# Trunk of a hybrid S5, attention and expert network on one core: the router's counts, the first expert's rows, the last down product, the last scatter and the last norm re-ordered

## The diff under test

It has six parts.

1. The last norm (two ScalarE square and root steps, two VectorE scalings, two stores) is issued by each engine ahead of its branch to a second pass, and once more inside the branch.
2. The last expert's last down block is computed by column halves: all of bank 4, then all of bank 5, and ScalarE and VectorE turn each half into `ye_hi` and `ye_lo`. The last scatter takes the halves in the same order.
3. The router's counts come from two products instead of five; the totals for the branch come from two further products in another bank, signalled apart.
4. The first expert's gathered rows are split into hi and lo by halves, each with its own signal, and VectorE does one of its four weight splits behind them rather than ahead.
5. Two runs of identity transposes are shorter (16 to 6 ahead of the counts, 18 to 10 behind the first gather).
6. New ones are put ahead of the state-space impulses (9), ahead of the last down block (24), and around the last scatter (5 and 2).

The diff, without the lines that only declare semaphores:

```diff
--- before.py
+++ after.py
@@ -671,19 +673,26 @@
 
             load_first_of_pass(0)
             load_pass(0)
+            sp.wait_ge(gather_ps, E)
+            sp.dma_start(final_gain[:, :], final_norm_g.unsqueeze(0).to_broadcast([P, D])).then_inc(const_in, 16)
+
+            def store(n):
+
+                if n:
+                    sp.wait_ge(out_done, 16 * TC)
+                for c in range(TC):
+                    sp.wait_ge(final_ready, TC * n + c + 1)
+                    sp.dma_start(out[0, c * P:(c + 1) * P, :], xn[:, c, :]).then_inc(out_done, 16)
+
+            store(0)
             sp.wait_ge(routed, 1)
             n_pass = sp.value_load(passes_i[0:1, 0:1], min_val=1, max_val=2)
             with sp.If(n_pass > 1):
                 load_first_of_pass(1)
                 load_pass(1)
-                sp.wait_ge(gather_ps, 2 * E)
-            sp.wait_ge(gather_ps, E)
-            sp.dma_start(final_gain[:, :], final_norm_g.unsqueeze(0).to_broadcast([P, D])).then_inc(const_in, 16)
-            for c in range(TC):
-                sp.wait_ge(final_ready, c + 1)
-                sp.dma_start(out[0, c * P:(c + 1) * P, :], xn[:, c, :]).then_inc(out_done, 16)
+                store(1)
+                sp.wait_ge(out_done, 2 * 16 * TC)
             sp.wait_ge(out_done, 16 * TC)
-
 
 
 
@@ -1097,6 +1106,13 @@
             act_e.wait_ge(top_diff, 1)
             activation(rt[:, :, 4, 0], rt[:, :, 3, 0], ACT.Exp).then_inc(top_exp, 1)
 
+            def first_gathered(n):
+
+                act_e.wait_ge(gather_ps, E * n + 1)
+                for k in range(2):
+                    activation(xeT_hi[:, 4 * k:4 * k + 4, :], bank(6 + k).rearrange("p (dc s) -> p dc s", dc=4),
+                               ACT.Copy).then_inc((first_hi, xeT_hi_ready)[k], 1)
+
             def gathered(n):
 
                 act_e.wait_ge(gather_ps, n)
@@ -1115,6 +1131,17 @@
                 m = DOWNS[at.block]
                 activation(turned_hi[:, 0:m, :].rearrange("p m s -> p (m s)"), bank(6, 2)[:, 0:m * P],
                            ACT.Copy).then_inc(turned_hi_ready, 1)
+
+            def last_out(at):
+
+                act_e.wait_ge(slot_gate_sb, E * (at.n + 1))
+                for k in range(2):
+                    if k == 0:
+                        act_e.wait_ge(half_ps, at.n + 1)
+                    else:
+                        act_e.wait_ge(part_used, at.parts(STAGE))
+                    activation(ye_hi[:, k * HALF:(k + 1) * HALF], bank(4 + k), ACT.Copy, scale=slot_gate[:, :]
+                               ).then_inc((half_hi, ye_hi_ready)[k], 1)
 
             def expert_out(at):
 
@@ -1171,7 +1198,7 @@
 
             def moe_pass(n):
                 first = Stage(n, 0, 0)
-                gathered(E * n + 1)
+                first_gathered(n)
                 if n:
                     for q in range(PART_SLOTS):
                         split_hi(act_e, first, q)
@@ -1185,16 +1212,19 @@
                     expert(n, it)
                 other_blocks(n, E - 1, True)
                 turned_over(Stage(n, E - 1, 2))
-                expert_out(Stage(n, E - 1, 3, tail=True))
+                last_out(Stage(n, E - 1, 3, tail=True))
+
+            def final_roots(n):
+                for c in range(TC):
+                    square(c, scat_add, SCATTERS * (n + 1) - 1 + c, hidden_act[:, :])
 
             moe_pass(0)
+            final_roots(0)
             act_e.wait_ge(routed, 1)
             n_pass = act_e.value_load(passes_i[0:1, 0:1], min_val=1, max_val=2)
             with act_e.If(n_pass > 1):
                 moe_pass(1)
-                act_e.wait_ge(scat_add, 2 * SCATTERS)
-            for c in range(TC):
-                square(c, scat_add, SCATTERS - 1 + c, hidden_act[:, :])
+                final_roots(1)
 
 
 
@@ -1658,6 +1688,17 @@
                 dve.tensor_copy(slot_token[:, :], bank(7)[:, 2 * E + 1:2 * E + 2]).then_inc(token_ready, 1)
                 dve.tensor_copy(slot_gates[:, :], bank(7)[:, 0:2 * E + 1]).then_inc(slot_sb, 1)
 
+            def first_gathered(n):
+
+                for k in range(2):
+                    if k == 0:
+                        dve.wait_ge(first_hi, n + 1)
+                    else:
+                        dve.wait_ge(xeT_hi_ready, E * n + 1)
+                    cols = slice(4 * k, 4 * k + 4)
+                    tt(xeT_lo[:, cols, :], bank(6 + k).rearrange("p (dc s) -> p dc s", dc=4),
+                       xeT_hi[:, cols, :].bitcast(F32), sub).then_inc((first_lo, xeT_lo_ready)[k], 1)
+
             def gathered(n):
 
                 dve.wait_ge(xeT_hi_ready, n)
@@ -1683,6 +1724,17 @@
 
                 dve.wait_ge(ye_hi_ready, it + ((E + 1) * n + 2))
                 stt(ye_lo[:, :], bank(4, 2), slot_gate[:, :], ye_hi[:, :].bitcast(F32), mul, sub).then_inc(ye_lo_ready, 1)
+
+            def last_out(n):
+
+                for k in range(2):
+                    cols = slice(k * HALF, (k + 1) * HALF)
+                    if k == 0:
+                        dve.wait_ge(half_hi, n + 1)
+                    else:
+                        dve.wait_ge(ye_hi_ready, (E + 1) * (n + 1))
+                    stt(ye_lo[:, cols], bank(4 + k), slot_gate[:, :], ye_hi[:, cols].bitcast(F32), mul, sub
+                        ).then_inc((half_lo, ye_lo_ready)[k], 1)
 
             def scattered(n, it, c, b=6):
 
@@ -1750,7 +1802,8 @@
                     dve.wait_ge(scat_ps, SCATTERS * n)
                 pick_tokens(E * n)
                 if n == 0:
-                    step(dve.tensor_reduce(passes[:, 0:1], bank(7)[:, TC * E:(TC + 1) * E], AX.X, ALU.max))
+                    dve.wait_ge(totals_ps, 1)
+                    step(dve.tensor_reduce(passes[:, 0:1], bank(5)[:, 0:E], AX.X, ALU.max))
                     step(ts(passes[:, 1:2], passes[:, 0:1], float(P), 1.0, ALU.is_gt, add))
                     dve.tensor_copy(passes_i[:, :], passes[:, 1:2]).then_inc(routed, 1)
                 dve.wait_ge(first_token_ps, n + 1)
@@ -1760,9 +1813,11 @@
                 dve.wait_ge(xn_out, 16 * TC)
                 no_expert_yet()
                 if n == 0:
-                    for q in range(2, PART_SLOTS):
+                    for q in range(2, PART_SLOTS - 1):
                         split_lo(dve, first, q)
-                gathered(E * n + 1)
+                first_gathered(n)
+                if n == 0:
+                    split_lo(dve, first, PART_SLOTS - 1)
                 if n:
                     for q in range(PART_SLOTS):
                         split_lo(dve, first, q)
@@ -1779,20 +1834,24 @@
                     expert(n, it)
                 other_blocks(n, E - 1, True)
                 turned_over(Stage(n, E - 1, 2))
-                expert_out(n, E - 1)
+                last_out(n)
                 for c in range(TC):
                     scattered(n, E, c, 6 * (1 - c))
 
+            def final_norm(n):
+                dve.wait_ge(const_in, 16)
+                for c in range(TC):
+                    invert(small[:, 8 + c:9 + c])
+                    stt(xn[:, c, :], x_res[:, c, :], small[:, 8 + c:9 + c], final_gain[:, :], mul, mul
+                        ).then_inc(final_ready, 1)
+
             moe_pass(0)
+            final_norm(0)
             n_pass = dve.value_load(passes_i[0:1, 0:1], min_val=1, max_val=2)
             with dve.If(n_pass > 1):
+                dve.wait_ge(out_done, 16 * TC)
                 moe_pass(1)
-
-            dve.wait_ge(const_in, 16)
-            for c in range(TC):
-                invert(small[:, 8 + c:9 + c])
-                stt(xn[:, c, :], x_res[:, c, :], small[:, 8 + c:9 + c], final_gain[:, :], mul, mul).then_inc(final_ready, 1)
-
+                final_norm(1)
 
 
 
@@ -1960,6 +2019,7 @@
             chunk_inputs(2)
             in_powers_T(3, 1)
             chunk_inputs(3)
+            keep_running(9, 0)
             for q in range(ROUNDS):
                 impulse(q)
             for q in range(2):
@@ -2244,14 +2304,14 @@
                              start=(dc == 0), stop=(dc == DC - 1))
                 ins.then_inc(logit_ps, 1)
 
-            keep_running(16, 2)
+            keep_running(6, 2)
             pe.wait_ge(sel_ready, 1)
-            counts = bank(7)
-            mm(counts[:, 0:E], upto[:, :], rt[:, 0, 7, :], start=True, stop=True)
-            mm(counts[:, E:2 * E], ones[:, :], rt[:, 0, 7, :], start=True, stop=False)
-            mm(counts[:, E:2 * E], upto[:, :], rt[:, 1, 7, :], start=False, stop=True)
-            mm(counts[:, 2 * E:3 * E], ones[:, :], rt[:, 0, 7, :], start=True, stop=False)
-            mm(counts[:, 2 * E:3 * E], ones[:, :], rt[:, 1, 7, :], start=False, stop=True).then_inc(cnt_ps, 1)
+            counts, totals = bank(7), bank(5)
+            mm(counts[:, 0:2 * E], upto[:, :], rt[:, :, 7, :], start=True, stop=False)
+            mm(counts[:, E:2 * E], ones[:, :], rt[:, 0, 7, :], start=False, stop=True).then_inc(cnt_ps, 1)
+            for c in range(TC):
```

(50 more changed lines are left out.)

## The computation

```python
def moe_ffn(h, router, w_gate_up, w_down):
    hf = h.reshape(-1, D_MODEL)                      # 256 x 1024
    logits = (hf @ router).astype(jnp.float32)
    top_vals, top_idx = lax.top_k(logits, TOP_K)     # 2 of 8
    gates = jax.nn.softmax(top_vals, axis=-1)
    combine = jnp.sum(jax.nn.one_hot(top_idx, N_EXPERTS, dtype=jnp.float32) * gates[..., None], axis=1)
    y = jnp.zeros_like(hf)
    for e in range(N_EXPERTS):                       # D_FF = 2816
        y = y + combine[:, e:e + 1].astype(hf.dtype) * swiglu(hf, w_gate_up[e], w_down[e])
    return y.reshape(shape)

def reference(x, ...):
    ...
        else:
            x = x + moe_ffn(h, moe_router[j], moe_w_gate_up[j], moe_w_down[j])
    return rms_norm(x, final_norm_g)
```

## Where the time went without the edit

| | |
|---|---|
| Median of 3 runs | 1285.71 us (1284.44 to 1288.48) |
| Profiled execution, own time | 1284.44 us |
| Its span in the trace | 1282.7 us |
| Mean granted TensorE clock | 0.987 |
| Busy: TensorE products | 1229.9 us (96%) |
| Busy: VectorE | 1018.5 us (79%) |
| Busy: ScalarE | 868.5 us (68%) |
| Chain that ended last | PE 88%, DVE 6%, ACT 4%, issue 1% |
| Moved by DMA | 354.24 MB, mean 276 GB/s |

### One profiled run, no edit

The page is one execution under the profiler, slowest core; times in us unless marked ns, Lnnn a source line. Parts: engine busy times, 40 slices in busy tenths (PEclk is TensorE's granted clock), DMA queues, the critical chain, the costliest instruction groups (busy, mean ns, idle before and its releaser), DMA issues.

```text
span 1282.7 us, 19959 instructions
## 1 busy us (share of the span) xinstructions
PE 1229.9 (96%) x6785; PEld 1054.6 (82%) x6785; DVE 1018.5 (79%) x1263; ACT 868.5 (68%) x1072; POOL 76.1 (6%) x84
## 2 busy tenths in 40 slices
PE   3899999999999899999999999999999999999995
PEld 2788888888898788898898898898898898898894
DVE  7975555555557756998998998998998998998994
ACT  8735544444455745787887887887877877877883
POOL 4826000000000000000000000000000000000000
PEclk8899999999999999999999999999999999999998
DMA  7159965555182047999999999999999999999950
GB/s 132 34 147 353 354 197 185 181 191 165 53 309 66 1 150 253 392 394 384 317 403 373 318 396 376 322 394 377 321 389 376 327 395 368 324 392 381 318 200 35
DMA packets 135002, 354.24 MB, mean 276 GB/s; under 512 B 23584, under 2 KB 64736, under 8 KB 123488
## 3 DMA queue, kind: packets, MB, share of 16 engines
q1 hardware_dynamic: 133504, 348.25, 75.6%
q0 software_dynamic: 1440, 5.24, 1.0%
HBM read 347.42 MB, written 3.67 MB: 274 GB/s over the span
## 4 chain that ended last, share of the span: by engine, by line
PE 88%; DVE 6%; ACT 4%; issue 1%; DMA 0%; DVEq 0%; SPq 0%; ACTq 0%; POOLq 0%
PE ps L1987 26%; PE ps L1989 26%; PE ps L1988 26%; PE ps L1804 5%; ACT hi L475 1%; DVE xin L1365 1%; DVE bp L1370 1%; PE ps L1862 1%; PE ps L2308 1%; PE ps L1876 1%; PE ps L2309 1%; PE ps L1933 1%; DVE lo L481 1%; ACT gain L796 0%; DVE xn L1410 0%
## 5 line engine op out<-in xcount | busy, mean ns | idle before, releaser
L481 DVE TENSOR_TENSOR lo<-raw,hi 128x1024 fp32r<-128x1024 f32 (+1 forms) x668 | 757.2, 1171 | 172.3 <-ACT hi L475 154.2
L475 ACT ACTIVATE hi<-raw 128x1024 fp32r<-128x1024 f32 (+1 forms) x674 | 673.7, 1019 | 266.8 <-PE ps L1989 265.9
L1987 PE MATMUL ps<-hi,xeT_hi 128*128 128x512 f32 (+1 forms) x768 | 288.7, 376 | 1.2 <-issue 1.2
L1989 PE MATMUL ps<-hi,xeT_lo 128*128 128x512 f32 (+1 forms) x768 | 285.4, 372 | 0.0
L1988 PE MATMUL ps<-lo,xeT_hi 128*128 128x512 f32 (+1 forms) x768 | 285.2, 371 | 0.0
L1987 PEld LDWEIGHTS ps<-hi,xeT_hi 128*128 128x128 f32 x768 | 144.6, 188 | 20.9 <-issue 1.4
L1989 PEld LDWEIGHTS ps<-hi,xeT_lo 128*128 128x128 f32 x768 | 144.2, 188 | 20.2
L1988 PEld LDWEIGHTS ps<-lo,xeT_hi 128*128 128x128 f32 x768 | 144.4, 188 | 19.5
L1987 PE MATMUL ps<-hi,turned_hi 128*128 128x512 f32 x352 | 138.3, 393 | 2.7 <-issue 2.7
L1989 PE MATMUL ps<-hi,turned_lo 128*128 128x512 f32 x352 | 138.3, 393 | 0.0
L1988 PE MATMUL ps<-lo,turned_hi 128*128 128x512 f32 x352 | 137.8, 392 | 0.0
(11 more groups left out here) (318 smaller groups left out, 1274.3 us busy)
## 6 DMA issues: line engine op xcount, KB each, us to landing
raw<-in_moe_w_gate_up_dram SPq DMA_DIRECT2D x256, 512.0 KB, 6.1
raw<-in_moe_w_down_dram SPq DMA_DIRECT2D x88, 1024.0 KB, 7.5
raw<-in_moe_w_gate_up_dram SPq DMA_DIRECT2D x128, 384.0 KB, 4.0
raw<-in_ffn_w_gate_up_dram SPq DMA_DIRECT2D x44, 512.0 KB, 6.2
raw<-in_attn_w_qkv_dram SPq DMA_DIRECT2D x24, 512.0 KB, 4.7
raw<-in_ffn_w_down_dram SPq DMA_DIRECT2D x22, 512.0 KB, 4.5
raw<-in_ssm_w_glu_dram SPq DMA_DIRECT2D x16, 512.0 KB, 6.4
raw<-in_attn_w_o_dram SPq DMA_DIRECT2D x8, 512.0 KB, 10.0
```

Of the source, the lines that this page charges most:

```text
L475: nc.scalar.activation(hi[at.slot(p)][:, 0:at.width(p)], raw[r][:, cols], ACT.Copy).then_inc(hi_ready, 1)
L481: dve.tensor_tensor(lo[at.slot(p)][:, 0:at.width(p)], raw[r][:, cols], hi[at.slot(p)][:, 0:at.width(p)].bitcast(F32), ALU.subtract).then_i ...
L1987: mm(o, left[0], right[0], start=first, stop=False)
L1989: return mm(o, left[1], right[0], start=False, stop=last)
```

## A guess before measuring

It took two stretches where TensorE waits for short chains of other engines as the places to gain: 1.0 + 1.6 + 1.6 + 1.7 + 1.9 - 0.3 = 7.5 us, giving 1278.3 us, range 1275.0 to 1282.0.

## Measured

The edit hardly moved the run time (-0.46%).

The changed kernel takes 1280.13 us (median of 6 runs, 1280.07 to 1280.67), the kernel before 1286.51 us (median of 6, 1283.86 to 1288.76). The ratio is 0.9954, with a 95% interval of 0.994 to 0.9967: faster by 0.46%. (The two medians alone give 0.9950.) The profiled execution of the changed kernel took 1280.67 us, with a span of 1278.9 us, 3.8 us less than the span before. The executions also lie much closer together than before, within 0.6 us instead of 4.9.

The account below looks back on a forecast made before the run.

Parts of the forecast that it names:

- The clock over the last down block: Ahead of the last down block: transposes filling TensorE's 2.67 us idle gap should give back 1.6 us.
- The halves behind the last product: Behind the last product: halving steps of 1.11 and 1.28 us, with half the scatter already done, saves 1.7 us.
- The norm ahead of the branch: At the end: without the branch ahead of VectorE's reciprocal, the last scaling ends 1.9 us sooner.
- What the branch costs behind the stores: At the end: the branch overlaps the landing of the stores and costs perhaps 0.3 us.
- The split of the first rows by halves: First gather: with three weight splits ahead and half the width, the first product starts about 1.6 us sooner.
- The expert stream: Between front and end: TensorE stays busy without waiting for transfers, so what the front saves should reach the end.
- The router: Front: counts come about 1.2 us earlier, taken as 1.0 us because 12 following transposes run at the lower clock.
- the strongest way to no gain: Branch's 2.4 us reappear behind stores, low clock stays through router, weight stream absorbs front's lead: about 1283 us.

Follow-up runs that it names:

- the end alone: Changed kernel with its front as before; only last down product, last scatter, last norm and the 24 transposes changed: 1282.37 us, ratio 0.9977.
- the front alone: Kernel before with 6, 10 and 9 idle transposes, two count and two totals products, first gathered rows by halves: 1283.67 us, ratio 0.9987.

## Review

### Why the prediction was right, and in which steps wrong

The prediction was 1278.3 us, with a range of 1275.0 to 1282.0; the kernel took 1280.13 us, 0.46% less than before (ratio 0.994 to 0.9967). Direction and range held. The sum was 7.5 us; the medians differ by 6.4 us and the traces by 3.8. Four of its terms were about right and two were wrong. That the medians come near the sum is in part luck: 2.6 of the 6.4 us are there only because the median execution of the kernel before was slower than the traced one, and no term of the sum stands for that.

**The main cause of the gain is the end.** From the last down block's first product to the end of the span it took 24.6 us before and 20.8 us after, which is the whole difference of the two traces. The stretch is 20.7 to 21.2 us in all six traces with the changed end, and 24.6 and 25.3 us in the two with the old one. With the end alone changed the kernel was 3.0 us faster than before (1282.37 against 1285.35 us), with the front alone 1.7 us; the intervals of these two overlap, so it is the traces that show where the larger part lies.

**The clock over the last down block** was put at 1.6 us. The forecast was that idle transposes in the gap ahead of it keep the clock up. In the trace before, TensorE idled for 2.67 us, and then the granted clock stood at 1.2 GHz for most of four microseconds; filled with 24 idle transposes, the stretch ran at full clock and the block was 1.62 us shorter. Without those transposes the changed kernel took 1281.75 us, 1.6 us more. But the one traced execution of it kept its full clock, so the 1.6 us are what is lost in some executions and not in each. The Trainium skill's page "TensorE: Matmul & The Clock Gate", section "What's actually happening", says that the gate judges recent activity on a beat of its own, which does not start with the kernel, so that the same kernel meets it at different points from run to run. By that rule, the traces agree: the same 2.67 us of idle time brought a fall twice and none once.

**The halves behind the last product**, the last output and its scatter done by column halves, were put at 1.7 us and gave 1.47. ScalarE's step went from 1.11 to 0.69 us and VectorE's from 1.28 to 0.75: half the width is 60% of the time, so there is a fixed part that the prediction halved as well.

**The norm ahead of the branch** was put at 1.9 us and gave 1.96, from the first scattered add to the end of the last scaling. **What the branch costs behind the stores** was put at 0.3 us and was 1.25: from the last scaling to the end of the span it took 3.09 us before and 4.34 after. With the norm behind the branch again this is 3.1 us, in the traces with the norm ahead of it 4.2 to 4.7. The net of the two is 0.7 us, which is also what the kernel lost with the norm put back (1280.84 us), though in that trace the scaling ended only 1.42 us later and the span was only 0.2 us longer. The failed step is the statement that the landing of the stores hides the branch. It is the other way round: in the three traces with the norm behind the branch SyncE waits 2.3 us for the stores at the very end, and in the five with the norm ahead of it it does not wait for them at all. Which engine's way through the branch ends last is not shown.

**The split of the first rows by halves** was put at 1.6 us and gave 1.66, from the slot tokens to the first expert's first product (9.68 us without it, in two traces, and 8.0 to 8.7 with it, in six). The expert stream neither took nor gave: 768.53 against 768.52 us between that product and the last down block, and with 16 idle transposes put back ahead of the counts, where the first product stood 3.2 us earlier, the span was shorter by 3.3 us. The prediction's reason, that no TensorE wait for a transfer stood there, holds. What the halves gave and what moving one weight split gave was not measured apart.

**The router**, with fewer count products and 6 instead of 16 idle transposes ahead of them, was put at 1.0 us gained and lost 1.91 from its first product to the slot tokens (9.84 us before, 11.75 after). This is the step that failed by most. Two things are in it:

- The term was too large even at full clock. In two traces without any fall of the clock in the router, both with 16 idle transposes, it took 8.85 us with five count products and 8.61 us with two plus two for the totals. VectorE had the counts 0.67 us earlier, but the next product stands behind the totals and 12 idle transposes, which take their 1.5 us wherever they begin. The prediction saw those transposes, took them to run at the lower clock, where in the trace before they took 1.51 us at the full one, and took only 0.2 us off for them.
- The clock stayed low for long. The low clock in the router lasted 10.2 us in four traces and 6.8 in the fifth of kernels with 6; with 16 it lasted 3.4 us, none and none in three. At the low clock the 12 transposes took 2.80 us and the 32 small router products up to 1.2 us more, and the router 11.75 us. With 16 put back and nothing else changed it took 8.61 us at full clock, and the time was 1278.69 us instead of 1280.13, with ranges that overlap. With 2 instead of the 12, at the same low clock, it took 9.85 us.

The prediction named the low clock in the router as part of the strongest way to no gain, but priced it nowhere in the sum. In the trace it cancels the 1.66 us of the split.

**What stays open.** That the 6 transposes are what keeps the clock low is argued and not shown. In the changed kernel's trace the clock fell at 472.2 us, ahead of the first shorter run of transposes (474.3 us), so these cannot have started that fall. In eight traces their number goes with how long it lasts. But the two traces without any fall there also had a higher granted clock in the first 60 us, 0.91 instead of 0.86 to 0.89, so those executions were different from the start. Among kernels with the changed end, five of 16 executions with 16 transposes had a mean granted clock of 0.993 or 0.994, and none of 23 with 6 was above 0.989. The kernel before spreads over 5.6 us between its executions and the changed one over 0.6. The slower executions of the kernel before have a lower mean granted clock (0.982 to 0.984 in the five slowest of 23, 0.989 to 0.990 in the six fastest). So the clock probably has a part in the 2.6 of the 6.4 us that the traces lack; that it causes them, and in which stretch, is not shown, since only one execution of that kernel was traced, and not one of the slowest. The 9 idle transposes ahead of the impulses were never tried alone; the first router product stood at 469.76 us in the trace of the changed end, which has none, and at 469.5 to 470.2 us in the six with them.

### What to carry to other kernels

Idle products that look like waste ahead of a short product chain may be what keeps TensorE's clock up through it. The runs here leave that open, so price their removal at the low clock's product times as well; and where such a run stands in front of a product on the critical chain, what is saved ahead of it is saved only if the run gets shorter too. Halving a step of about a microsecond gives some 40% of it, not half. Work moved ahead of a branch is worth what stands behind it, less the branch's cost at its new place, which should be read from the trace and not taken as hidden. And when executions of one kernel spread over more microseconds than a term is worth, compare their granted clocks before giving the difference to the change.

### What the runs showed of the hardware

- A register load and a branch past the second pass cost VectorE 1.94 to 2.61 us and ScalarE 2.13 to 2.56 us of idle time ahead of their next work, in three traces. On VectorE it was 2.78 to 2.82 us from the compare to the next instruction's wait, part of it while the last add still ran. The Trainium skill's page "Advanced Engine Details and Errata", section "Control Flow Timing", gives about 108 ns for a compare-and-branch. The trace shows only wait, load and jump together, and for a sum it is the measured times that count.
- The same idle time of 2.67 us ahead of the same products was followed by a fall of the clock in two traces (granted 0.57 over 1259 to 1263 us in one of them) and by none in the third.
- In 23 executions of the kernel before, the time went with the mean granted clock: 1283.73 to 1284.07 us at 0.989 to 0.990, 1288.02 to 1289.35 us at 0.982 to 0.984. A median of few runs of it moved from 1285.4 to 1288.3 us between sets while its fastest run stayed at 1283.8.
- The changed kernel's executions came within 0.6 us of each other. With 16 instead of 6 idle transposes ahead of the counts they spread over 4.5 us, from 1277.34 to 1281.85, at clocks of 0.987 to 0.994.
